# Attention value product with the values' high and low parts stationary and normalized probabilities moving, its result in the feature layout

### Which function is being tuned?

```python
def block_attention(q, k, v):                      # per block of 128 queries
    s = jnp.einsum('bqhd,bkhd->bhqk', qblk, k) * scale
    p = jax.nn.softmax(s, axis=-1)
    return jnp.einsum('bhqk,bkhd->bqhd', p, v)
...
q = rms_norm(concat([q_nope, q_pe]), q_head_g)     # 64 + 32 wide
k = rms_norm(concat([k_nope, k_pe]), k_head_g)
o = block_attention(q, k, v)                       # 512 tokens x (8 heads x 64)
a = o @ w_o                                        # 512 -> 1024
...
mix = sigmoid(g_a) * a + sigmoid(g_b) * b          # then @ w_out, residual, expert lookup
```

### What was edited?

The value product of a head changes its form. Before: 16 pairs of (query tile, key tile), the transposed probabilities stationary, 64 value columns moving, float32. After: 8 matmuls of 512 columns on float32r. The stationary operand VV holds the values' high part in 64 columns and their low part in the other 64; the moving operands are the high part PTH (four key tiles) and the low part PTL (four more) of the transposed probabilities. The result has features on partitions: one half of the partitions holds the product with the values' high part, the other that with the low part. ScalarE copies one half across to the other partitions (MOVED), and VectorE adds the two into OT.

The probabilities are normalized before they are transposed: VectorE takes the reciprocal of each tile's sums and multiplies PR in place. ScalarE, not VectorE, now copies the transposed tile (PTH), and VectorE subtracts to get PTL; each PSUM bank of transposes is free only after the subtraction. GpSimd splits the values of each head into VV. The transposes of O are gone; OH and OL are made from OT, three of four pairs within the last head, and block J_WO takes pairs 0 to 2 of both halves before pair 3. ScalarE's split of the next weight block and its second gate follow the four copies. The second gate block puts one k-step fewer ahead of the transposes and one more behind them. The head loop of ScalarE is a loop of three pairs and one pair written out, and KV is laid out by head.

```diff
@@ TensorE
-                        by_columns(1, 2 * a + 1, range(0, 3))
+                        by_columns(1, 2 * a + 1, range(0, 2))
                         for t in range(TT):
-                            by_columns(1, 2 * a + 1, range(3 + t, 4 + t))
-                            pe.wait_ge(S.head_exp, count(l, "head_exp", 4 * h + t + 1))
+                            by_columns(1, 2 * a + 1, range(2 + t, 3 + t))
+                            pe.wait_ge(S.probs_normed, count(l, "probs_normed", 4 * h + t + 1))
...
-                        by_columns(1, 2 * a + 1, range(7, 8)).then_inc(S.block_used, 1)
+                        by_columns(1, 2 * a + 1, range(6, 8)).then_inc(S.block_used, 1)
+                        pe.wait_ge(S.values_split, count(l, "values_split", h + 1))
                         pe.wait_ge(S.probs_taken, count(l, "probs_taken", 4 * h + 4))
-                        for t in range(TT):
-                            for k in range(TT):
-                                m = pe.matmul(PS[:, 5, t * VH:(t + 1) * VH], PT[:, k, t * P:(t + 1) * P],
-                                              KV[:, k, bass.ds(h * P + NOPE, VH)], start=k == 0, stop=k == TT - 1)
+                        for k in range(TT):
+                            pe.matmul(PS[:, 5, :], VV[:, a, k, :], PTH[:, :, k, :], start=k == 0, stop=False)
+                        for k in range(TT):
+                            m = pe.matmul(PS[:, 5, :], VV[:, a, k, :], PTL[:, :, k, :], start=False, stop=k == TT - 1)
                         m.then_inc(S.head_output, 1)
-                pe.wait_ge(S.head_stored, count(l, "head_stored", HEADS))
-                for w in range(4):
-                    for t in range(TT):
-                        m = pe.transpose(PS[:, 4 + w, t * P:(t + 1) * P], O[:, t, w * P:(w + 1) * P], IDN[:])
-                    m.then_inc(S.attn_transposed, 1)
@@ TensorE, two_tiles
+                    if j == J_WO:
+                        steps = [(h, k) for ks in ((0, 1, 2), (3,)) for h in range(2) for k in ks]
@@ ScalarE, in each head
                             act.activation(PR[:, t, :], PS[:, 2 + t, :], ACT.Exp, bias=NMX[:, t:t + 1],
                                            accum_out=RSM[:, t:t + 1]).then_inc(S.head_exp, 1)
+                        for t in range(TT):
+                            act.wait_ge(S.probs_transposed, count(l, "probs_transposed", 4 * h + t + 1))
+                            act.activation(PTH[:, t].rearrange("p k q -> p (k q)"), PS[:, 7 - t % 2, :],
+                                           ACT.Copy).then_inc(S.probs_high, 1)
                         gate(1)
+                        if last and a:
+                            for w in range(3):
+                                round_pair(w)
+                        here, there = slice(a * VH, a * VH + VH), slice(VH - a * VH, 2 * VH - a * VH)
+                        act.wait_ge(S.head_output, count(l, "head_output", h + 1))
+                        act.activation(MOVED[here, :], PS[there, 5, :], ACT.Copy).then_inc(S.half_moved, 1)
@@ VectorE
+                def norm_probs(h, t):
+                    dve.wait_ge(S.head_exp, count(l, "head_exp", 4 * h + t + 1))
+                    dve.reciprocal(RIN[:, t:t + 1], RSM[:, t:t + 1])
+                    dve.drain()
+                    dve.tensor_scalar(PR[:, t, :], PR[:, t, :], RIN[:, t:t + 1], None, ALU.mult).then_inc(S.probs_normed, 1)
...
                         dve.tensor_reduce(NMX[:, t:t + 1], PS[:, 2 + t, :], AX, ALU.max, negate=True).then_inc(S.head_max, 1)
+                        if t > 0:
+                            norm_probs(h, t - 1)
+                    norm_probs(h, TT - 1)
                     for t in range(TT):
-                        dve.wait_ge(S.probs_transposed, count(l, "probs_transposed", 4 * h + t + 1))
-                        dve.tensor_copy(PT[:, :, t * P:(t + 1) * P],
-                                        PS[:, 7 - t % 2, :].rearrange("p (k q) -> p k q", k=TT)).then_inc(S.probs_taken, 1)
...
+                        dve.wait_ge(S.probs_high, count(l, "probs_high", 4 * h + t + 1))
+                        dve.tensor_tensor(PTL[:, t].rearrange("p k q -> p (k q)"), PS[:, 7 - t % 2, :],
+                                          PTH[:, t].rearrange("p k q -> p (k q)").bitcast(F32), ALU.subtract).then_inc(S.probs_taken, 1)
+                    if last:
+                        for w in range(3):
+                            low_pair(w)
+                    rows = slice(a * VH, a * VH + VH)
+                    dve.wait_ge(S.half_moved, count(l, "half_moved", h + 1))
+                    dve.tensor_tensor(OT[rows, bass.ds(pair, 1), :].rearrange("p o t -> p (o t)"), PS[rows, 5, :], MOVED[rows, :],
+                                      ALU.add).then_inc(S.head_stored, 1)
@@ GpSimd, in each head
+                        if k % 2 == 0:
+                            h, a = 2 * i + k // 2, k // 2
+                            values = KV[:, bass.ds(h, 1), :, NOPE:].rearrange("p o t e -> p (o t) e")
+                            pool.wait_ge(S.head_output, count(l, "head_output", h - 1))
+                            apart(pool)
+                            pool.tensor_copy(VV[:, a, :, 0:VH], values)
+                            pool.drain()
+                            pool.tensor_tensor(VV[:, a, :, VH:], values, VV[:, a, :, 0:VH].bitcast(F32),
+                                               ALU.subtract).then_inc(S.values_split, 1)
```

More of the change, by code:

```diff
@@ L98 @@
     heads_variance=1, heads_rms=1, head_sliced=8, head_transposed=8, head_high=8, head_low=8,
-    gate_applied=16, head_scores=32, head_max=32, head_exp=32, probs_transposed=32,
-    probs_taken=32, head_output=8, head_stored=8, attn_transposed=4, attn_high=4, attn_low=4, mix_full=8,
+    gate_applied=16, head_scores=32, head_max=32, head_exp=32, probs_normed=32, probs_transposed=32,
+    probs_high=32, probs_taken=32, values_split=8, head_output=8, half_moved=8, head_stored=8, attn_high=4, attn_low=4, mix_full=8,
     mix_high=8, key_scores=16, key_scores_taken=16, best_shifted=8, best_exp=1, choice_ready=1,
@@ L109 @@
 )
-STARTS = dict(low_part=2, block_used=4, residual_added=7, weighted=4, v_low=2, head_stored=1, key_scores=2,
+STARTS = dict(low_part=2, block_used=4, residual_added=7, weighted=4, v_low=2, head_stored=1, head_output=2, key_scores=2,
               key_scores_taken=2, routing_stored0=1, routing_stored1=1, pair_done=2, gelu_done=2, slot_done=3,
@@ L171, in program @@
         PR = at("PR", 0, [P, TT, SEQ])
-        PT = at("PT", 8 * K, [P, TT, SEQ])
+        PTH = at("PTH", 8 * K, [P, TT, TT, P], F32R)
+        PTL = at("PTL", 0, [P, TT, TT, P], F32R)
         XS = [at(f"XS{n}", (8, 48)[n] * K, [P, TT, D]) for n in range(2)]
@@ L176, in program @@
         MIXL = at("MIXL", 28 * K, [P, GROUPS, SEQ], F32R)
-        O = at("O", 20 * K, [P, TT, SEQ])
+        OT = at("OT", 20 * K, [P, GROUPS, SEQ])
+        VV = at("VV", 40 * K, [P, 2, TT, 2 * VH], F32R)
+        MOVED = at("MOVED", 44 * K, [P, SEQ])
         QH = at("QH", 28 * K, [P, SEQ], F32R)
@@ L198, in program @@
         WB = at("WB", 36 * K + 10560, [P, SEQ + 2 * PAD])
-        KV = at("KV", 52 * K, [P, TT, D])
+        KV = at("KV", 52 * K, [P, HEADS, TT, NOPE + VH])
         YH = at("YH", 36 * K, [P, GROUPS, SEQ], F32R)
         YL = at("YL", 44 * K, [P, GROUPS, SEQ], F32R)
-        OH = at("OH", 52 * K, [P, GROUPS, SEQ], F32R)
-        OL = at("OL", 60 * K, [P, GROUPS, SEQ], F32R)
+        OHL = at("OHL", 52 * K, [P, GROUPS, 2, SEQ], F32R)
+        OH, OL = OHL[:, :, 0], OHL[:, :, 1]
         SQC = at("SQC", 68 * K, [P, 5, SEQ])
@@ L588, in two_tiles @@
                 def two_tiles(j, mh, ml, bank):
-                    for h in range(2):
-                        for k in range(4):
+                    steps = [(h, k) for h in range(2) for k in range(4)]
+                    if j == J_WO:
+                        steps = [(h, k) for ks in ((0, 1, 2), (3,)) for h in range(2) for k in ks]
+                    for h, k in steps:
                             if j == J_WPO and h == 0:
@@ L904, in _ @@
                     act.wait_ge(S.qkv_product, count(l, "qkv_product", t + 5))
-                    act.activation(KV[:, t, :].rearrange("p (x e) -> p x e", x=2),
-                                   PS[:, 2 * t:2 * t + 2, :], ACT.Copy,
+                    act.activation(KV[:, :, t, :], PS[:, 2 * t:2 * t + 2, :].rearrange("p x (h e) -> p (x h) e", e=P), ACT.Copy,
                                    scale=CN[:, 2, 4 + t:5 + t]).then_inc(S.qkv_taken, 1)
@@ L921, in _, with round_pair, heads @@
                                    ACT.Copy).then_inc(S.taken_by_act, 1)
-                with act.Fori(0, HEADS // 2) as pair:
+                def round_pair(w):
+                    act.wait_ge(S.head_stored, count(l, "head_stored", 2 * w + 2))
+                    act.activation(OH[:, w, :], OT[:, w, :], ACT.Copy).then_inc(S.attn_high, 1)
+                def heads(pair, last):
```

(33 more changed lines are left out.)

### What did one profiled run look like?

How to read it: one execution, slowest core, us unless ns; L and a number is a source line. 1 busy time by engine, 2 the same in 40 slices (tenths; PEclk the granted TensorE clock), 3 DMA queues, 4 the chain that set the end, 5 groups by cost and what they waited for, 6 DMA issues and landing times.

```text
span 3318.1 us, 52454 instructions
## 1 busy us (share of the span) xinstructions
PE 3164.0 (95%) x16946; PEld 2781.2 (84%) x16946; DVE 2483.5 (75%) x4220; ACT 1336.4 (40%) x2351; POOL 1087.9 (33%) x621
## 2 busy tenths in 40 slices
PE   7999999999989999999999999999997999999999
PEld 5888799899878888887877877998997888888887
DVE  4554499899688787887645554998996897878876
ACT  4333333355444333343344333333553334343434
POOL 3443354400134333341044434443001333333310
PEclk9999999999999999999999999999998999999999
DMA  3211234588898998998622112445898998989895
GB/s 110 83 51 51 102 128 129 187 301 326 327 343 322 335 340 319 331 336 327 220 103 70 51 57 102 137 134 191 320 329 320 336 344 318 330 321 350 319 336 200
DMA packets 249542, 774.29 MB, mean 233 GB/s; under 512 B 20352, under 2 KB 124928, under 8 KB 216320
## 3 DMA queue, kind: packets, MB, share of 16 engines
q1 hardware_dynamic: 212480, 503.53, 43.4%
q0 software_dynamic: 36864, 268.45, 21.4%
HBM read 689.59 MB, written 82.31 MB: 233 GB/s over the span
## 4 chain that ended last, share of the span: by engine, by line
PE 52%; DVE 14%; issue 13%; DMA 10%; DVEq 7%; ACT 3%; POOL 1%; SPq 0%; ACTq 0%; POOLq 0%
PE PS L471 15%; PE PS L473 15%; PE PS L472 15%; DMA VRAW<-in_peer_v 7%; DVEq L1564 6%; DVE VLO L1550 4%; DVE ROWS L1478 4%; PE PS L757 3%; DVE X L1484 2%; PE PS L651 2%; DMA ROWS<-in_peer_rows,LIST 2%; ACT VHI L1074 1%; DVE WLO L1553 1%; POOL RL L1598 1%; PE PS L713 1%
## 5 line engine op out<-in xcount | busy, mean ns | idle before, releaser
L471 PE MATMUL PS<-XH,RH 128*128 128x384 f32 (+1 forms) x2720 | 979.4, 360 | 17.9 <-DVE XL L1199 9.8
L1598 POOL TENSOR_TENSOR RL<-RAW,RH 128x1024 fp32r<-128x1024 f32 x294 | 728.6, 2487 | 749.7 <-ACT RH L864 749.2
L473 PE MATMUL PS<-XH,RL 128*128 128x384 f32 (+1 forms) x2720 | 953.2, 350 | 0.0
L472 PE MATMUL PS<-XL,RH 128*128 128x384 f32 (+1 forms) x2720 | 952.1, 350 | 0.0
L1632 POOL DMA_INDIRECT ROWS<-in_peer_rows,LIST x256 | 291.2, 1137 | 1315.1 <-DVE X L1484 1283.7
L471 PE MATMUL PS<-VHI,WHI 128*128 128x512 f32 x1536 | 607.1, 395 | 69.8 <-DVE WLO L1553 69.3
L473 PE MATMUL PS<-VHI,WLO 128*128 128x512 f32 x1536 | 603.2, 393 | 0.0
L472 PE MATMUL PS<-VLO,WHI 128*128 128x512 f32 x1536 | 602.9, 392 | 0.0
L471 PEld LDWEIGHTS PS<-XH,RH 128*128 128x128 f32 x2720 | 513.6, 189 | 46.5 <-DVE XL L1199 13.1
L472 PEld LDWEIGHTS PS<-XL,RH 128*128 128x128 f32 x2720 | 514.2, 189 | 27.7
L473 PEld LDWEIGHTS PS<-XH,RL 128*128 128x128 f32 x2720 | 512.3, 188 | 28.7
(11 more groups left out here) (235 smaller groups left out, 3423.7 us busy)
## 6 DMA issues: line engine op xcount, KB each, us to landing
RAW<-in_peer_u SPq DMA_DIRECT2D x256, 512.0 KB, 4.6
VRAW<-in_peer_v SPq DMA_DIRECT2D x256, 512.0 KB, 5.9
RAW<-in_stream SPq DMA_DIRECT2D x128, 512.0 KB, 3.4
route_dram<-STAGE SPq DMA_DIRECT2D x64, 768.0 KB, 7.0
GC<-route_dram SPq DMA_DIRECT2D x64, 768.0 KB, 10.5
gelu_dram<-GS SPq DMA_DIRECT2D x152, 192.0 KB, 4.4
GB<-gelu_dram SPq DMA_DIRECT2D x32, 768.0 KB, 12.5
GEL<-gelu_dram SPq DMA_DIRECT2D x6, 768.0 KB, 7.9
```

The costliest lines, as they stand in the source:

```text
L471: pe.matmul(acc, sh, mh, start=first, stop=False)
L472: pe.matmul(acc, sh, ml, start=False, stop=False)
L473: return pe.matmul(acc, sl, mh, start=False, stop=last)
L1598: pool.tensor_tensor(RL[:, k % 4, :], RAW[:, k % 2, :], RH[:, k % 4, :].bitcast(F32), ALU.subtract).then_inc(S.low_part, 1)
```

### How long did it take before?

| what | value |
|---|---|
| median of three runs | 3324.43 us (3320.78 to 3326.95) |
| profiled execution, span | 3318.1 us |
| busy: TensorE, VectorE, ScalarE, GpSimd | 95%, 75%, 40%, 33% of the span |
| eight heads of the first layer, 146.45 to 309.50 us: TensorE busy | 161.55 of 163.05 us |
| the same stretch: VectorE, ScalarE, GpSimd busy | 80.26, 63.63, 70.20 us |
| granted TensorE clock in it | 1.00 |
| TensorE, second head: its first query transpose | 166.87 us |
| TensorE, third head: its first query transpose | 187.27 us |
| value product matmuls in the trace (line 651) | 512, of two layers, 32 a head |

### What was expected?

The prediction took TensorE to bound the attention heads. It summed 31 us (value product) + 4 us (stage end) - 8 us (bank wait and longer chain) = 27 us saved, giving 3297 us, range 3288 to 3311 us.

### Faster or slower?

The edit hardly moved the run time (-0.45%).

| | before | after |
|---|---|---|
| median of the runs taken together | 3322.53 us (6 runs) | 3304.81 us (6 runs) |
| ratio, 95% interval | | 0.9955 (0.9935 to 0.9975) |
| profiled execution, span | 3318.1 us | 3304.4 us |
| first head to output product, layer one | 166.01 us | 158.51 us |
| output product to first residual row | 43.64 us | 44.81 us |

The changed kernel is faster by 15 us (0.45% of 3322.53), between 8 and 22 us by the interval; the two medians stand 17.7 us apart. In a later series of runs the same two kernels gave 0.9966 (0.9945 to 0.9986). The text goes by the ratios, which set every kernel against the kernel before of its own series.

The account below looks back on a forecast made before the run.

Parts of the forecast that it names:

- TensorE bounds the heads, and what it gives up moves everything behind it: In the attention heads TensorE is busy 161.55 of 163.05 us, so shortening its own work moves everything behind it.
- The product falls from 3.78 to 1.84 us, 31 us in all: Value product of each head: eight float32r matmuls starting 0.23 us apart save 1.94 us a head, 31 us in 16 heads.
- VectorE's multiplications between the maxima make the bank of the third transpose late: In each head, reciprocals and multiplications delay the first subtraction and the third transpose's bank; 0.5 us a head, 8 us lost.
- ScalarE's weight split and gate, which it now does later, have slack: In the heads, ScalarE's later weight split and gate were claimed to have slack; no cost was put on them.
- The end of the stage gives 2 us a layer: Behind the eighth head, 2.7 us of transposes and splits before the output product go; 2 us counted a layer, 4 in all.
- Slower, if GpSimd holds the multiplications up by 3 us a head: In the heads, GpSimd's gate and value instructions delay VectorE's multiplications; 3 us a head, about 3340 us; chance of slower 0.04.

### Why was the prediction right in its direction and range, and too high in its gain?

The change makes the value product of each head with 8 float32r matmuls instead of 16 small float32 products. 3297 us was forecast, with a range of 3288 to 3311 us, and a gain of 27 us; the result was 3304.81 us and a gain of 15 us (8 to 22). **The main cause of the gain is that the value product takes 1.92 us of TensorE instead of 3.61 us in each of 16 heads, of which 0.94 us a head is given back in a new wait for a PSUM bank.** The two attention stages are 12.7 us shorter by the traces: 27.0 us of the product, less 15.1 us of the wait, and 0.7 us at the end of the stage.

- *TensorE bounds the heads, and what it gives up moves everything behind it.* Right. With the half of the product that reads the low parts issued three times, the value product took 3.73 us again and the kernel was 0.46% slower than before (0.28% to 0.65%); with the new wait taken away, by four banks instead of two, the head went from 19.62 to 18.67 us and the time to 0.9893 of before.
- *The product falls from 3.78 to 1.84 us, 31 us in all.* The mechanism was right, the size a bit high: 3.78 us was the duration of the row, which holds the end of the last matmul, while the next instruction started 3.61 us after the first. 1.69 us a head, 27 us in all.
- *VectorE's multiplications between the maxima make the bank of the third transpose late; 0.5 us a head, 8 us in all.* Here the sum went wrong. The mechanism was the right one: with the multiplications left out the wait was gone and the head took 18.65 us. But the step's own times (the bank wanted at 180.35 us and free at 180.8 to 181.4 us) said 0.45 to 1.05 us late, and the sum took the low end. Measured were 0.97 us at the third transpose (2.10 - 1.13), and 0.94 us a head over all, 15.1 us instead of 8. The step's times also don't follow from its rows: 2.75 us of maxima from 174.14 us and four times 0.6 to 0.9 us end at 179.3 to 180.5 us, not at 180 to 180.7, so by its rows the low end would have meant no wait at all. And the path was told through VectorE alone, where it runs through ScalarE too: the fourth maximum stands behind the second multiplication, ScalarE's fourth exponential waits for that maximum, and the copy ahead of the subtraction stands behind the exponential. Moving the fourth multiplication behind the first subtraction would give only 0.1 to 0.2 us by my estimate.
- *ScalarE's weight split and gate, which it now does later, have slack.* Right: with the wait taken away the head took 18.67 us, what 20.40 us less the 1.69 us of the product leave, so nothing else held TensorE up.
- *The end of the stage gives 2 us a layer.* This missed nearly all of its size. It gave 1.5 us (from the end of the last value product, by starts, to the output product: 2.85 us before and 1.33 us after) and took 1.2 us back in the output product, whose pairs come late: 0.3 to 0.4 us a layer. Three low parts that would take 0.69 us each took 4.60 us together, beside GpSimd's weight split and gate, and the last pair stood behind them.
- *Nothing outside the attention was priced.* The change puts 40 more VectorE instructions into the program, and the code behind them moves. Before, three jumps back in the expert loop of each layer cost VectorE 6.5 to 8.4 us each, after none does; and three in the key selection cost 3.2 to 4.4 us instead of 0.8 us. Moved alike without the change, the kernel before took 0.9995 (0.9979 to 1.001) of its time, so the two nearly cancel, and the 12.7 us of the traces are what the change itself gives of the measured 15. Moved by 48 more instructions, to where both are short, the changed kernel took 0.9929 instead of 0.9966 of the time before: 12 us that belong to no part of the diff. The traces show 5 of these 12 us between the key selection and the first expert product; where the rest comes from stays open.
- *Slower, if GpSimd holds the multiplications up by 3 us a head.* It didn't come to that: of the four multiplications of a head only the first two took longer than 0.49 us, up to 0.66 us longer (1.15 - 0.49), and 0.76 us together in the second head (0.57 + 0.19). How much of the 0.97 us of wait this makes isn't settled. In the second head these 0.76 us lie on VectorE's path to the fourth maximum; in the third head the first multiplication took 0.64 instead of 1.06 us, and the second and third transposes still stood 2.17 us apart. No run took GpSimd's work away.

The Trainium skill's page "SBUF — State Buffer", section "SBUF: two separate sides", says that VectorE and GpSimd share one pair of ports, and that a GpSimd instruction or a VectorE instruction in a two-port mode or with two inputs in SBUF, whichever comes first, keeps it to its end. The trace agrees as far as it goes: the multiplication took 1.06 us where a gate multiplication ran beside it, and ended 0.28 us behind it (176.34 and 176.06 us); it took 0.49 us where GpSimd did nothing.

### What carries over to other kernels?

Where one engine bounds a loop, price the work that a change takes off it by the distance between starts, and then ask which buffer comes free later, since work put on a helper engine ahead of a release turns into a wait of the bounding engine; two more banks took that wait away, 15.7 us of stage time in two layers. Follow the path to that release through every engine that it crosses. Where a helper's instruction shares a port with another engine's, price it at its time beside that engine. And after adding instructions to an engine with long loops, look at the idle time at each jump back, and time the kernel with the code moved: in the changed kernel a move alone was worth about as much as the change, 12 us, and in the kernel before it was worth nothing.

### What did the runs show of the hardware that was not expected?

- A jump back in a loop of VectorE costs 0.7 to 0.8 us or several microseconds, by the place of the loop in the engine's program alone. In the key selection 0.72 to 0.82 us in the kernel before and in the changed one with 48 increments, 3.2 to 4.4 us in the changed kernel and in the one before with 40; in the expert loop 6.5 to 8.4 us in the kernel before, at most 0.83 us in the others. The Trainium skill's page "Runtime: NRT & Kernel Launch", section "Instruction fetch mechanics", says that instructions are fetched in blocks of 256, of which two are held, and that a jump whose target is in neither stalls for a fetch. The traces agree with it as far as they go: the idle time depends on where the loop lies and on nothing else that was changed. Which blocks are held at a jump isn't seen in them.
- The stall isn't paid in full. Three stalls 2.9 us longer lengthened the stretch from key products to choice by 2 to 3.5 us in most layers, and by 9.8 us once (249.1 against 239.3 us, layer two of the changed kernel's first trace).
